# Every SBUF buffer of a two-block transformer kernel begins at a multiple of 64 bytes

**Profiler page.** How to read it: one execution, slowest core, us unless ns; L and a number is a source line. 1 busy time by engine, 2 the same in 40 slices (tenths; PEclk the granted TensorE clock), 3 DMA queues, 4 the chain that set the end, 5 groups by cost and what they waited for, 6 DMA issues and landing times.

```text
span 1029.1 us, 19068 instructions
## 1 busy us (share of the span) xinstructions
PE 1012.9 (98%) x7777; PEld 968.6 (94%) x7777; DVE 800.4 (78%) x801; ACT 503.0 (49%) x590; POOL 504.7 (49%) x294
## 2 busy tenths in 40 slices
PE   9999999999999999999999999999989999999997
PEld 7999999998999999999999999988989978899886
DVE  5788778799886578878677859998978787667764
ACT  6443433477532463443343765777667454343432
POOL 4566757510043027557577689999940004314400
PEclk9999999999999999999999999999999999999999
DMA  8968677646340266677677366572236526675641
GB/s 270 323 213 270 210 253 236 209 141 184 90 157 1 82 206 213 217 258 229 230 248 241 95 214 166 126 230 82 83 120 204 168 64 227 231 236 182 217 151 41
DMA packets 165997, 188.33 MB, mean 183 GB/s; under 512 B 10574, under 2 KB 155548, under 8 KB 165820
## 3 DMA queue, kind: packets, MB, share of 16 engines
q1 hardware_dynamic: 165580, 186.13, 56.8%
q0 software_dynamic: 192, 1.36, 0.4%
q10 hardware_dynamic: 176, 0.14, 0.1%
HBM read 186.58 MB, written 1.05 MB: 182 GB/s over the span
## 4 chain that ended last, share of the span: by engine, by line
PE 89%; POOL 4%; DVE 4%; ACT 2%; issue 1%; DMA 0%; ACTq 0%; DVEq 0%; POOLq 0%
PE ps L1996 55%; PE ps L2040 11%; PE ps L2048 9%; PE ps L2273 2%; POOL con L755 2%; PE ps L2219 2%; POOL work L758 2%; PE ps L2406 1%; PE ps L2144 1%; PE ps L2088 1%; ACT wh L789 1%; DVE wl L1281 1%; POOL work L751 1%; PE ps L2007 1%; PE ps L2420 1%
## 5 line engine op out<-in xcount | busy, mean ns | idle before, releaser
L1996 PE MATMUL ps<-xh,wh 128*128 128x256 f32 x1208 | 345.6, 286 | 2.5 <-DVE xl L1630 0.9
L1996 PE MATMUL ps<-xl,wh 128*128 128x256 f32 x1208 | 341.6, 283 | 0.0
L1996 PE MATMUL ps<-xh,wl 128*128 128x256 f32 x1208 | 341.6, 283 | 0.0
L1286 DVE TENSOR_TENSOR wl<-raw,wh 128x2048 fp32r<-128x2048 f32 x78 | 245.8, 3151 | 59.6 <-ACT wh L795 59.6
L1996 PEld LDWEIGHTS ps<-xh,wh 128*128 128x128 f32 x1208 | 231.4, 192 | 7.0 <-issue 5.5
L1996 PEld LDWEIGHTS ps<-xl,wh 128*128 128x128 f32 x1208 | 231.6, 192 | 0.5
L1996 PEld LDWEIGHTS ps<-xh,wl 128*128 128x128 f32 x1208 | 231.5, 192 | 0.0
L795 ACT ACTIVATE wh<-raw 128x2048 fp32r<-128x2048 f32 x78 | 149.0, 1912 | 144.5 <-PE ps L1996 144.5
L1281 DVE TENSOR_TENSOR wl<-raw,wh 128x2048 fp32r<-128x2048 f32 (+1 forms) x72 | 177.3, 2469 | 32.9 <-ACT wh L789 32.1
L649 POOL TENSOR_TENSOR ada_raw<-ada_raw,c_act 128x2048 f32<-128x2048 f32 x24 | 89.7, 3738 | 216.1 <-DMA ada_raw<-in_w_ada 211.1
L789 ACT ACTIVATE wh<-raw 128x2048 fp32r<-128x2048 f32 (+1 forms) x74 | 139.0, 1883 | 66.3 <-PE ps L1996 53.5
(11 more groups left out here) (415 smaller groups left out, 1852.2 us busy)
## 6 DMA issues: line engine op xcount, KB each, us to landing
raw<-in_ffn_w_in SPq DMA_DIRECT2D x43, 1024.0 KB, 7.4
ada_raw<-in_w_ada SPq DMA_DIRECT2D x24, 1024.0 KB, 5.3
raw<-in_ffn_w_out SPq DMA_DIRECT2D x22, 1024.0 KB, 4.9
raw<-in_w_in SPq DMA_DIRECT2D x18, 1024.0 KB, 5.4
raw<-in_w_mlp_in SPq DMA_DIRECT2D x16, 1024.0 KB, 5.5
raw<-in_w_mlp_out SPq DMA_DIRECT2D x16, 1024.0 KB, 4.9
raw<-in_w_mix_in SPq DMA_DIRECT2D x14, 1024.0 KB, 5.3
raw<-in_w_mix_out SPq DMA_DIRECT2D x4, 1024.0 KB, 5.2
```

What stands on the lines that cost most here:

```text
L1286: dve.tensor_tensor(wl[:, s % SLOTS, :], raw[:, s % SLOTS, :], wh[:, s % SLOTS, :].bitcast(F32), ALU.subtract).then_inc(low_done, 1)
L1996: mm = pe.matmul(bank[:, m * T:(m + 1) * T], w[:, k, m * P:(m + 1) * P], r[:, k, :], start=(m == 0 and k == 0 and j == 0), stop=(k == KT - ...
```

**Timings so far.**

- time, median of 3 runs: 1030.65 us (1028.95 to 1031.07)
- span of the profiled execution: 1029.1 us
- TensorE (PE) busy: 1012.9 us, 98%
- VectorE (DVE) busy: 800.4 us, 78%
- ScalarE (ACT) busy: 503.0 us, 49%
- GpSimd (POOL) busy: 504.7 us, 49%
- HBM: 186.58 MB read, 182 GB/s over the span
- granted TensorE clock: 0.96 to 1.00 in every stretch read

**Reference program.**

```python
def swiglu_ffn(x, w_in, w_out):
    gate, up = jnp.split(x @ w_in, 2, axis=-1)
    return (jax.nn.silu(gate) * up) @ w_out

def reference(...):
    # block 1: ffn, mixer (short convolution + gated delta rule), ffn, norm
    h = h + 0.5 * swiglu_ffn(rmsnorm(h, ffn1_norm), ffn1_w_in, ffn1_w_out)
    u = rmsnorm(h, mix_norm) @ w_mix_in
    ...
    h = h + jnp.concatenate([y_conv, y_gdn], axis=-1) @ w_mix_out
    h = h + 0.5 * swiglu_ffn(rmsnorm(h, ffn2_norm), ffn2_w_in, ffn2_w_out)
    x = rmsnorm(h, final_norm)
    # block 2: modulation c_act @ w_ada, 31-tap convolution and latent attention, gates, MLP
    mod = c_act @ w_ada + b_ada
    ...
    y = jnp.square(jax.nn.relu(h @ w_mlp_in)) @ w_mlp_out
    return x + gate2 * rms_norm(y, g_post_mlp)
```

**Modification.** Three small buffers get a size that is a multiple of 64 bytes (`con` by 12 padding floats among the constants and by rounding up, `c_act` and `a_log` by columns that are not used), and the pieces that are cut from `work1` and `work2` begin at multiples of 16 floats. With that every buffer begins at a multiple of 64 bytes. The instructions, their shapes and their order stay.

```diff
-for _name, _width in (... ("qk_scale", 1), ("swap", P),
+for _name, _width in (... ("qk_scale", 1), ("line_end", 12), ("swap", P),
...
-CON_FLOATS = max(N_CONST, N_CONST_BOTH + KT * T + 2 * T)
+LINE = 16
+
+
+def whole_lines(n):
+
+    return (n + LINE - 1) // LINE * LINE
+
+
+CON_FLOATS = whole_lines(max(N_CONST, N_CONST_BOTH + KT * T + 2 * T))
...
-        c_act = sb("c_act", [P, KT])
+        c_act = sb("c_act", [P, LINE])[:, 0:KT]
...
-        a_log = sb("a_log", [4, 2])
+        a_log = sb("a_log", [4, LINE])[:, 0:2]
...
         def w1(n):
-            used["w1"] += n
-            return work1[:, used["w1"] - n:used["w1"]]
+            begin = whole_lines(used["w1"])
+            used["w1"] = begin + n
+            return work1[:, begin:begin + n]
 
         def w2(n):
-            used["w2"] += n
-            return work2[:, used["w2"] - n:used["w2"]]
+            begin = whole_lines(used["w2"])
+            used["w2"] = begin + n
+            return work2[:, begin:begin + n]
```

More of the change, by code:

```diff
@@ L62 @@
 C = {}
-for _name, _width in (("ident", P), ("ones", P), ("eps", 1), ("eps_sq", 1), ("inv_freq", 1), ("qk_scale", 1), ("swap", P),
+for _name, _width in (("ident", P), ("ones", P), ("eps", 1), ("eps_sq", 1), ("inv_freq", 1), ("qk_scale", 1), ("line_end", 12), ("swap", P),
                       ("causal", 3 * P), ("upper", P), ("levels", LEVELS * P), ("row_of", 64), ("grp_row_of", 32),
```

**After the run.** Faster: a run takes 0.74% less time than it did.

The changed kernel takes 1023.68 us (median of 4 runs, 1021.80 to 1023.84), the kernel before 1030.28 us beside it (4 runs, 1028.95 to 1031.07). The ratio is 0.9926, with a 95% interval of 0.9914 to 0.9939: 0.74% faster, by 6.6 us. 15 us were forecast, and the time lies above the stated range.

What follows compares the result with a forecast made beforehand. TensorE's gapless matmuls bound the kernel; 12.7 to 15.2 us (L1996), 1.2 us (440 others) and 1 to 2 us (512 columns) gave 15 to 18.5 us, less up to 2.5 us waiting: likeliest gain 15 us, 1015.6 us, range 1011 to 1021.

Steps and rivals of the forecast that it cites:

- what bounds the kernel: TensorE: its matmuls, 89% of the chain (L1996 alone 55%), follow without a gap, so only their pitch can move the time.
- the step from "faster stream" to "better start": L2040 (`fh`, `fl`) against L1996: the moving operand's start at a multiple of 64 bytes saves 2.5 to 3 ns per 256 columns.
- a third stream with `xl`: L2144, with L2040's shapes and kind of weights but streaming `xl`: 283 ns, like L1996, against 280 ns for L2040.
- the largest term: L1996's 5064 matmuls (three groups of 1208, three of 480) were to save 12.7 to 15.2 us.
- Some 440 others of this shape: Matmuls outside L1996 with its shape, 256 columns: to save about 1.2 us.
- turn into waiting ahead of the convolution: Before the 31-tap convolution GpSimd's taps set the pace; up to 2.5 us saved by some 880 matmuls becomes waiting.
- the 512-column matmuls: About 400 matmuls streaming `wh` or `wl`, 233 ns each: to save 2.5 to 5 ns apiece, 1 to 2 us.
- The way to a slower end: `fh` fast for another reason, nothing saved; GpSimd's taps, some 40 us, 5% longer: 1032.7 us; chance of slower 0.03.

**Why the prediction was wrong.**

The kernel got faster by 6.6 us, to 1023.68 us, and by the forecast it would have been 15 us, to 1015.6 us, with 1011 to 1021 us as the range. The direction was right; the cause named for it was not.

**Right: what bounds the kernel.** It was said that TensorE's matmuls follow one another without a gap and make up 89% of the chain, so only the time from one matmul's start to the next can move the end. After the change TensorE has 88% of the chain, and its streams saved 6.5 us of the 7.2 us between the profiled spans. Another 1.4 us is a stretch in which the kernel before was granted a lower clock, and 0.5 us went the other way at the start.

**Wrong: the step from "faster stream" to "better start".** The prediction took two streams of the same shape, one of `fh` at a multiple of 64 bytes with 117.5 ns from start to start, one of `xh` and `yh` 32 bytes past such a multiple with 120.6 ns (waits between slabs included; from start to start alone it is 120 ns), and put the difference down to the start of the moving operand. Its check was a third stream with `xl`, which was slow as well. But the check could not tell two things apart: `xl` differs from `fl` in its start and in its distance from the weights. When `xh` and `xl` got a start at a multiple of 64, 576 of their matmuls took 69.44 us in place of 69.45 us. That the kernel got faster all the same is luck: the padding that was to align the buffers happened to change two of their three distances from the weights.

**What was at work, the main cause of the measured gain:** the distance in SBUF between the operand that TensorE streams and the buffers out of which it loads its weights. The change widened two small buffers by 32 bytes each, and with that moved `yh` from a distance of 0 to 64 bytes and `fh` from -96 to -64 bytes (modulo 512, as tiles of weights begin 512 bytes apart), while `xh` stayed at 0. From one start to the next, `yh` went from 120 to 117.8 ns, `fh` in the first feed-forward from 117.4 to 113.7 ns, `xh` not at all. With the padding of `con` taken back, so that every buffer behind it is off a multiple of 64 again at the same distances, the gain stayed for the most part: 1025.87 us beside 1031.14 us. With the alignment kept and all distances made 0, it was gone: 1030.49 us. With every buffer at a multiple of 128, and `yh` and `fh` 128 bytes from the weights, it was gone as well: 1031.72 us. With `xh` and `xl` moved to a distance of 64 bytes, their stream fell to 118 ns, and the kernel took 1021.34 us. And with `wl` alone moved by 64 bytes, the `xh` stream, itself unmoved, fell from 120 to 118 ns, and the kernel took 1023.08 us beside 1031.39 us: the other side of the distance is the weights. Counted over the streams alone, which leaves the clock out, the change saved 6.5 us, and these five runs, in their order, 6.9, -0.3, -0.4, 12.4 and 10.3 us against the kernel before. The Trainium skill, page "TensorE: Matmul & The Clock Gate", section "Step-by-step: what each phase is for", says that TensorE reads SBUF by two independent ports, one for the streamed operand and one for the weights. In time the two are not independent here, and the measurement decides: the run with `wl` moved shows a coupling of 2 ns in 120 ns. The same page, section "Back-to-back issue gap", says that the spacing in a stream of weight loads and matmuls is set by both; with that the traces agree, as moving weights alone changed the spacing, from 120 to 118 ns.

**Mis-sized by it: the largest term.** 5064 matmuls of the main line were to save 2.5 to 3 ns each, 12.7 to 15.2 us. 3624 of them stream `xh` or `xl` and saved nothing; the 1440 with `yh` or `yl` saved some 2.2 ns, 3.0 us in all. That is 9.7 to 12.2 us too little, more than the whole shortfall of 8.4 us. Some 440 others of this shape were to give 1.2 us and gave 0.4 us. The streams of `fh`, for which the sum had no term, gave 1.6 us, all of it in the first feed-forward. Up to 2.5 us were to turn into waiting ahead of the convolution; hardly any did, since the matmuls there stream mostly `xh` and saved little. With `xh` and `xl` moved, 1.0 us was lost there.

**Right in size, not in its reason: the 512-column matmuls.** 1 to 2 us were forecast, 1.6 us were measured (5.60 to 5.50 us for 24, fifteen times, and 0.1 us). But with the padding of `con` taken back, so that `wh` and `wl`, their moving operands, began 32 bytes past a multiple of 64 as before, they were as fast as after the change (11.08 us for 48, against 11.20 us before), so it isn't their start either. With all distances at 0 they took 11.04 us.

**The way to a slower end** was that `fh` is fast for another reason and that GpSimd's taps get 5% longer. Of its first half the cause came true, but not that nothing is saved. The second half did not: the taps' two groups went from 62.4 and 44.1 us to 60.1 and 46.0 us, 0.4 us less in all.

**Left open.** How a distance becomes a spacing: 0 gave 120 ns throughout, 64 gave 117.8 ns, -64 gave 113.7 or 117.7 ns, 128 and -128 gave 118.7 to 119.7 ns, and the 512-column matmuls follow another rule. With `wl` moved, matmuls sped up whose own weights and next weights lie in `wh`, at a distance of 0 still; so the distance from the tile being loaded is not the whole of it. What decides between 113.7 and 117.7 ns at the same distance is open too. At this distance every round of `fh` behind a stream at 120 ns had the fast spacing, and behind one at 118 ns most rounds had the slow one. But the first round with `xh` and `xl` moved took 5.45 us for 48 behind a stream at 118 ns, and so did the last round of the second feed-forward with the padding of `con` taken back. No run was made to test it.

**What to carry to other kernels.**

Where a kernel is bound by back-to-back matmuls with a weight load for each, compare the time from start to start among streams of the same shape: if it differs, look at the distance between the streamed operand and the weights, move one of them by 64 bytes of unused space, and measure every stream again: here moving `wl` sped up the `xh` stream and slowed that of `fh` (5.46 to 5.68 us for 48). Round addresses are no aim in themselves: here buffers that all began at multiples of 128 bytes gave 118.7 to 120 ns and no gain. And before a difference between two rows is put down to one property, list what else differs between their operands; here addresses counted from one another, not from zero.

**What the runs showed of the hardware that was not expected.**

The time from one matmul's start to the next settles into a steady value that can differ at the same addresses: in the changed kernel 48 matmuls with `fh` took 5.46 us in the first feed-forward and 5.65 us in the second, in each round of ten.

After the convolution, where TensorE had been busy for only 5.2 to 5.9 of the last 9 us in all seven profiled executions, the clock granted to the next 48 matmuls was 1.2 GHz for part of the time in four of them, and cost 1.4 to 2.3 us there (7.32 to 8.19 us for 48 matmuls, in place of 5.92 us). The lowest stretch is that of the kernel with `xh` moved (us, PE busy, granted clock, DMA share, GB/s):

```profile
745.00:753.80 8.80, 5.03 (x33) 0.90 0.01 2
753.80:762.00 8.20, 8.14 (x49) 0.69 0.43 135
```

The same instructions on GpSimd took other times in the two kernels. The two groups of the convolution's taps before (count, busy us, mean ns, idle before), then after:

```profile
L755 POOL TENSOR_SCALAR con<-work,vec 128x256 f32<-128x256 f32 x66 | 62.4, 958 | 3.3
...
L758 POOL TENSOR_TENSOR work<-work,con 128x512 f32<-128x512 f32 x33 | 44.1, 1337 | 2.8
```

```profile
L765 POOL TENSOR_SCALAR con<-work,vec 128x256 f32<-128x256 f32 x66 | 60.1, 923 | 3.3
...
L768 POOL TENSOR_TENSOR work<-work,con 128x512 f32<-128x512 f32 x33 | 46.0, 1393 | 2.8
```

The one got 35 ns shorter and the other 56 ns longer, and on this path the two nearly cancel. The seven kernels show only two such pairs: 62.2 to 62.4 and 44.1 us before the change, with `xh` moved, with `wl` moved and with every buffer at a multiple of 128; 60.1 to 60.2 and 45.9 to 46.3 us after the change, with the padding of `con` undone and with all distances 0. The addresses modulo 512 bytes do not sort them, since the taps' operands have the same ones after the change, with `xh` moved and with `wl` moved. What does is open.
